# Two weight fronts in one transfer ahead of the first input block, and the order of the opening products

### What is the reference?

```python
h = rms_norm(x, norm_mix_g)
proj = h @ w_in                      # x: 1024 x 1024
q, k, v, z, xbc, dt_raw, g_att, g_ssm = split(proj)
xbc = silu(causal_conv(xbc, conv_w) + conv_b)   # 3072 columns
y = ssd_scan(xs, dt, A, B, C) + d_skip * xs     # then the gate, norm and w_o_ssm
o_att = window_attention(q, k, v, ...)
x = x + merged(o_att, y) @ w_out
x = x + peer(rms_norm(x, norm_ffn_g), ...)      # top-k retrieval of experts
x = x + (p @ w_ple) * sigmoid(rms_norm(x, norm_ple_g) @ w_ple_gate)
```

### Which lines change?

The first quarters of both tiles become one array, laid out on the host, and come in one transfer of 256 KB, the first on the queue, into a place that a later buffer uses. ScalarE and VectorE split both with one instruction each, before the input. TensorE's order in a block changes. GpSimd's first three loads wait for input block 2.

```diff
-        front_in = [sem(f"front_in{b}") for b in range(RAW)]
-        front_high, front_low = sem("front_high"), sem("front_low")
+        fronts = conv[:, 0, 0:2 * FRONT * P].rearrange("p (n c) -> p n c", n=2)
+        front_in, front_high, front_low = sem("front_in"), sem("front_high"), sem("front_low")
...
+            sp.dma_start(conv[:, 0, 0:2 * FRONT * P], a["w_fronts"]).then_inc(front_in, 16)
             for k in range(KD):
...
                 sp.dma_start(staging[:, k % DEPTH, :], a["x_t"][k * P:(k + 1) * P, :]).then_inc(a_in[k % DEPTH], 16)
-                if k == 0:
-                    for n in two:
-                        load_part(n, slice(0, FRONT * P), front_in)
                 if 1 <= k <= 2:
-                    load_part(k - 1, slice(FRONT * P, D), raw_in)
+                    load_back(k - 1)
...
         def _(pool):
+            pool.wait_ge(a_in[2], 16)
             for dst, what in ((rel_bias[:], "rel_bias"), (onehot, "bucket_onehot"), (unseen, "unseen")):
...
+                def split_there(what, front, n, k):
+                    if k == 0:
+                        pe.wait_ge(front, 1)
+                    elif k == FRONT:
+                        pe.wait_ge(what, n + 1)
                 for k in range(KD):
-                    if k == 0:
-                        pe.wait_ge(front_high, 1)
+                    split_there(high, front_high, 0, k)
                     pe.wait_ge(a_high, k + 1)
-                    if k == FRONT:
-                        pe.wait_ge(high, 1)
                     multiply_block(0, k, w_hi, h_hi, k == 0, False)
+                    split_there(low, front_low, 0, k)
+                    multiply_block(0, k, w_lo, h_hi, False, False)
+                    split_there(high, front_high, 1, k)
+                    multiply_block(1, k, w_hi, h_hi, k == 0, False)
                     pe.wait_ge(a_low, k + 1)
-                    multiply_block(0, k, w_hi, h_lo, False, False)
-                    if k == 0:
-                        pe.wait_ge(front_low, 1)
-                    if k == FRONT:
-                        pe.wait_ge(low, 1)
-                    mm = multiply_block(0, k, w_lo, h_hi, False, k == KD - 1)
+                    mm = multiply_block(0, k, w_hi, h_lo, False, k == KD - 1)
                     if k == KD - 1:
                         mm.then_inc(product, 1)
                     if k == KD - 2:
                         rel_rows()
-                    if k == 0:
-                        pe.wait_ge(front_low, 2)
-                    if k == FRONT:
-                        pe.wait_ge(low, 2)
-                    multiply_input(1, k)
+                    multiply_block(1, k, w_hi, h_lo, False, False)
+                    split_there(low, front_low, 1, k)
+                    mm = multiply_block(1, k, w_lo, h_hi, False, k == KD - 1)
+                mm.then_inc(product, 1)
...
-            def split_front(n):
-                act.wait_ge(front_in[n], 16)
-                act.activation(w_hi[:, n, 0:FRONT * P], w_raw[:, n, 0:FRONT * P], ACT.Copy).then_inc(front_high, 1)
+            def split_fronts():
+                act.wait_ge(front_in, 16)
+                act.activation(w_hi[:, :, 0:FRONT * P], fronts, ACT.Copy).then_inc(front_high, 1)
...
                 act.activation(rstd_col[:], const.ones[:, 0:BLOCKS], ACT.Copy)
+                split_fronts()
                 act.wait_ge(gain_in, 16)
                 for k in range(KD):
...
-                    if k == 0:
-                        split_front(0)
-                        split_front(1)
...
+            def split_fronts():
+                dve.wait_ge(front_high, 1)
+                dve.tensor_tensor(w_lo[:, :, 0:FRONT * P], fronts, w_hi[:, :, 0:FRONT * P].bitcast(F32), ALU.subtract
+                                  ).then_inc(front_low, 1)
...
             def split_input():
+                split_fronts()
                 dve.wait_ge(gain_in, 16)
                 for k in range(KD):
...
-                    if k == 0:
-                        for n in two:
-                            split_part(n, slice(0, FRONT * P), front_high, front_low)
...
+def first_columns(w, n, count):
+    return w[:n * P, :count].reshape(n, P, count).transpose(1, 0, 2).reshape(P, n * count)
...
+        "w_fronts": first_columns(w_xbc, 2, KD // 4 * P),
```

More of the change, by code:

```diff
@@ L355, in load, with load_back @@
                 sp.dma_start(w_raw[:, n % RAW, :], a["w_xbc"][n * P:(n + 1) * P, :]).then_inc(raw_in[n % RAW], 16)
-            def load_part(n, cols, arrived):
-                sp.dma_start(w_raw[:, n, cols], a["w_xbc"][n * P:(n + 1) * P, cols]).then_inc(arrived[n], 16)
+            def load_back(n):
+                back = slice(FRONT * P, D)
+                sp.dma_start(w_raw[:, n, back], a["w_xbc"][n * P:(n + 1) * P, back]).then_inc(raw_in[n], 16)
+            sp.dma_start(conv[:, 0, 0:2 * FRONT * P], a["w_fronts"]).then_inc(front_in, 16)
             for k in range(KD):
@@ L859, in split, with split_back @@
                                   ALU.subtract).then_inc(low, 1)
-            def split_part(n, cols, made, kept):
-                dve.wait_ge(made, n + 1)
-                dve.tensor_tensor(w_lo[:, n, cols], w_raw[:, n, cols], w_hi[:, n, cols].bitcast(F32), ALU.subtract).then_inc(kept, 1)
+            def split_fronts():
+                dve.wait_ge(front_high, 1)
+                dve.tensor_tensor(w_lo[:, :, 0:FRONT * P], fronts, w_hi[:, :, 0:FRONT * P].bitcast(F32), ALU.subtract
+                                  ).then_inc(front_low, 1)
+            def split_back(n):
+                back = slice(FRONT * P, D)
+                dve.wait_ge(high, n + 1)
+                dve.tensor_tensor(w_lo[:, n, back], w_raw[:, n, back], w_hi[:, n, back].bitcast(F32), ALU.subtract).then_inc(low, 1)
             def split_input():
+                split_fronts()
                 dve.wait_ge(gain_in, 16)
@@ L871, in split_input @@
                                              ).then_inc(a_low, 1)
-                    if k == 0:
-                        for n in two:
-                            split_part(n, slice(0, FRONT * P), front_high, front_low)
                     if 1 <= k <= 2:
-                        split_part(k - 1, slice(FRONT * P, D), high, low)
+                        split_back(k - 1)
                     if k >= 1:
@@ L2428, in shared_arrays @@
     order = np.arange(Q_HEADS).reshape(KV_HEADS, HEADS_PER_KV)[:, list(HEAD_ORDER)].reshape(-1)
+    w_xbc = stationary_tiles(np.concatenate([xs, b, c], axis=1)[:, conv_order])
     mix = [np.concatenate([k, v], axis=1), q, z, g_ssm, g_att, one["w_o_ssm"], one["w_o_attn"], one["w_out"]]
@@ L2434, in shared_arrays @@
         "ffn_gain_row": one["norm_ffn_g"],
-        "w_xbc": stationary_tiles(np.concatenate([xs, b, c], axis=1)[:, conv_order]),
+        "w_xbc": w_xbc,
+        "w_fronts": first_columns(w_xbc, 2, KD // 4 * P),
         "w_dt": by_partition(dt).reshape(P, KD * SSM_HEADS),
```

### What did one profiled run look like?

How to read it: one execution, slowest core, us unless ns; L and a number is a source line. 1 busy time by engine, 2 the same in 40 slices (tenths; PEclk the granted TensorE clock), 3 DMA queues, 4 the chain that set the end, 5 groups by cost and what they waited for, 6 DMA issues and landing times.

```text
span 888.8 us, 10273 instructions; the slowest of 8 cores (882.7 to 888.8 us)
## 1 busy us (share of the span) xinstructions
PE 761.9 (86%) x3074; PEld 503.4 (57%) x3074; DVE 576.7 (65%) x1012; ACT 290.8 (33%) x511; POOL 212.4 (24%) x190
## 2 busy tenths in 40 slices
PE   8999999999999999999995677775977687767777
PEld 7687888888888767557772233242424243222335
DVE  5688677675766668767948655655656455675554
ACT  7343322212213068668612121311212121321523
POOL 0323310200200000000012444244433343434360
PEclk9999999999999999999996899799898888878899
DMA  7651244210200599999999999999999999999992
GB/s 234 158 166 48 73 142 125 72 43 30 72 24 1 186 295 324 335 297 296 297 335 326 312 328 340 333 319 334 331 333 328 340 326 341 337 325 329 336 334 79
DMA packets 36086, 212.93 MB, mean 240 GB/s; under 512 B 5072, under 2 KB 6960, under 8 KB 14400
## 3 DMA queue, kind: packets, MB, share of 16 engines
q0 software_dynamic: 20448, 138.04, 47.1%
q1 hardware_dynamic: 15440, 74.23, 26.2%
q10 hardware_dynamic: 144, 0.00, 0.0%
HBM read 211.69 MB, written 0.57 MB: 239 GB/s over the span
## 4 chain that ended last, share of the span: by engine, by line
PE 53%; DMA 23%; DVE 11%; issue 7%; ACT 3%; POOL 2%; DVEq 0%; ACTq 0%; POOLq 0%; SPq 0%
DMA peer_rows<-in_peer_uv,peer_expert 19%; PE prefix_odd_banks L472 11%; PE banks L472 11%; PE peer_expert_acc L2021 10%; PE banks L1283 3%; DVE peer_rows L2244 3%; DMA peer_rows<-in_peer_u_v,peer_expert 3%; PE prefix_sums L640 3%; PE prefix_turn L601 2%; POOL peer_rows L1899 2%; PE banks L503 2%; PE banks L1307 2%; PE banks L1309 1%; PE banks L1308 1%; DVE prefix_conv L906 1%
## 5 line engine op out<-in xcount | busy, mean ns | idle before, releaser
L2021 PE MATMUL peer_expert_acc<-peer_rows,peer_diagonal 128*128 128x512 f32 x480 | 249.0, 678 | 97.9 <-ACT peer_diagonal L2113 97.9
L1899 POOL DMA_INDIRECT peer_rows<-in_peer_uv,peer_expert x120 | 145.0, 1208 | 457.7 <-DVE peer_expert L2188 228.2
L2021 PEld LDWEIGHTS peer_expert_acc<-peer_rows,peer_diagonal 128*128 128x128 f32 x480 | 101.9, 219 | 237.5 <-issue 237.5
L2244 DVE SCALAR_TENSOR_TENSOR peer_rows<-peer_rows,peer_h 128x1024 f32<-128x1024 f32 x128 | 155.2, 1225 | 110.8 <-DMA peer_rows<-in_peer_uv,peer_expert 103.1
L2106 ACT ACTIVATE peer_hidden<-peer_hidden 128x4 f32<-128x4 f32 (+1 forms) x44 | 9.0, 204 | 285.1 <-DVE peer_rows L2244 285.1
L472 PE MATMUL banks<-split_input,prefix_w_hi 128*128 128x512 f32 x320 | 89.2, 399 | 1.7 <-ACT prefix_w_hi L715 1.2
L472 PE MATMUL prefix_odd_banks<-split_input,prefix_w_hi 128*128 128x512 f32 x320 | 89.4, 401 | 0.0
L906 DVE SCALAR_TENSOR_TENSOR prefix_conv<-prefix_padded,prefix_taps,prefix_conv 128x1024 f32<-128x1024 f32 x60 | 81.6, 1360 | 6.3
L472 PEld LDWEIGHTS prefix_odd_banks<-split_input,prefix_w_hi 128*128 128x128 f32 x320 | 59.6, 188 | 15.7 <-issue 2.0
L472 PEld LDWEIGHTS banks<-split_input,prefix_w_hi 128*128 128x128 f32 x320 | 59.0, 188 | 16.6 <-issue 3.2
L472 PE MATMUL prefix_odd_banks<-split_input,prefix_w_lo 128*128 128x512 f32 x160 | 50.3, 395 | 0.0
(11 more groups left out here) (393 smaller groups left out, 1144.2 us busy)
## 6 DMA issues: line engine op xcount, KB each, us to landing
stream<-in_w_stream SPq DMA_DIRECT2D x38, 1024.0 KB, 11.9
prefix_w_raw<-in_w_xbc SPq DMA_DIRECT2D x18, 512.0 KB, 3.5
fifth<-in_w_stream SPq DMA_DIRECT2D x8, 1024.0 KB, 6.9
prefix_staging<-in_x_t SPq DMA_DIRECT2D x8, 512.0 KB, 6.4
prefix_staging<-in_w_xbc SPq DMA_DIRECT2D x4, 512.0 KB, 11.8
prefix_staging<-scratch_own_sum POOLq DMA_DIRECT2D x4, 512.0 KB, 5.1
early_chunk<-in_w_stream SPq DMA_DIRECT2D x1, 2048.0 KB, 12.0
peer_rows<-in_peer_uv,peer_expert POOLq DMA_INDIRECT x120, 11.3
```

The costliest lines, as they stand in the source:

```text
L1899: pool.indirect_dma_start(rows[:, r, :], None, a["peer_uv"], bass.IndirectOffsetOnAxis(ap=expert[:, slot:slot + 1], axis=0)).then_inc(gath ...
L2021: mm = pe.matmul(expert_acc[:, half, :], diagonal[:, slot % DIAGONALS, :], rows[:, slot % RING, D + half * HALF:D + (half + 1) * HALF], st ...
L2244: dve.scalar_tensor_tensor(out=u, in0=u, scalar=1.0, in1=h[:], op0=ALU.mult, op1=ALU.mult, accum_out=hidden[:, slot:slot + 1]).then_inc(do ...
```

### How fast was the old version?

| | us |
|---|---|
| median of 3 runs | 909.3 |
| lowest and highest | 906.21 and 912.65 |
| the profiled execution's own time | 890.42 |
| its span, slowest of 8 cores | 888.8 |
| spans of the 8 cores | 882.7 to 888.8 |
| TensorE busy | 761.9 (86%) |
| VectorE busy | 576.7 (65%) |
| ScalarE busy | 290.8 (33%) |

### Faster or slower?

Slower: a run takes 1.9% more time than it did.

| | kernel before | changed kernel |
|---|---|---|
| median of 23 runs each | 908.97 us | 907.03 us |
| lowest | 887.95 us | 905.28 us |
| ratio to before, 95% interval | | 1.0187 (1.0173 to 1.0201) |
| the profiled execution's own time | 890.42 us | 907.66 us |
| its span, slowest core | 888.8 us | 906.1 us |

The two ways to read this disagree: by the medians the changed kernel is 1.9 us shorter, by the ratio 1.9% longer. The ratio counts only runs within 1.5% of the fastest one of the same kernel: for the kernel before those near 890 us, for the changed kernel those near 907 us (906.9 / 1.0187 = 890.2 us).

What follows compares the result with a forecast made beforehand. The opening was taken to wait for transfers, then TensorE, whose holes bound the gain. Savings of 0.56 us and 0.4 us, about 1.0 us of 909.3 us, gave 908.4 us, range 902 to 914 us.

Steps and rivals of the forecast that it cites:

- No change within 1%, 908.4 us: Whole kernel: 908.4 us, no measurable change; chance 0.89 within 1%, 0.06 faster and 0.05 slower by over 1%.
- the base, one level at 909.3 us: Whole kernel before the change: 909.3 us, with earlier runs spread from 906.21 to 912.65 us.
- About 0.56 us from the earlier first product: Opening: TensorE's first product starts once block 0 is scaled, at 9.13 us against 9.69 us, saving about 0.56 us.
- The risk that was named, block 0 behind the fronts: Opening: 256 KB of fronts queued ahead delay block 0, ScalarE and VectorE begin about 1.5 us later; about 911 us.
- 0.4 us from the order: Opening: high-part products for both tiles go before the first with the input's rest, covering 0.4 us of waits for VectorE.
- The total of 1.0 us: Opening: earlier first product plus covered waits for VectorE, together about 1.0 us, 0.11% of 909.3 us.
- What the opening saves does pass to the end: From opening to kernel end: a shift of the opening carries through, since TensorE carries the prefix that follows.
- A shift of GpSimd's loads: Opening: putting off three small loads may let the gain land sooner, at most the rest of the 1.2 us hole.
- the first hole: Opening: TensorE's 1.2 us wait for the fronts, between the end of its warm-up and its first product.

### Why was the prediction right or wrong?

**The main cause of the measured 1.9% is the clock that was granted, on pairs of cores and for about 160 us at a time, and not the work of the opening.** In the changed kernel's profiled execution cores 6 and 7 ran at 0.81 of TensorE's full clock from about 15 to 176 us, and cores 2 and 3 from about 312 to 470 us; these four have spans of 902.1 to 906.1 us, the other four 881.5 to 885.4 us. The time is that of the slowest core, so one such stretch on any pair makes a step from about 889 to about 907 us. Both kernels were mostly on the upper step in the first comparison (13 of 23 runs of the kernel before, 18 of 23 of the changed one), but three runs of the kernel before were on the lower one, and the ratio 1.0187 sets those against the changed kernel's upper step. On like steps the means were 908.8 and 907.0 us, 0.2% less. When the same two kernels were timed in turn on three chips, the changed one had ratios of 0.9977, 0.9987 and 0.9986 (the last with an interval that reaches 1.0000).

The Trainium skill, page "TensorE: Matmul & The Clock Gate", section "Part 1: The HAM clock gate", tells of a limiter that sets the clock to 13/16 when three cores of a die run dense products, for the whole die and as long as the load lasts. The level agrees with the trace (0.81). The rest doesn't, and the measurement decides: in the trace cores 6 and 7 were at 0.81 while cores 4 and 5 of their die were at 1.00 with TensorE just as busy, and the clock came back at 176 us with TensorE still fully busy.

**No change within 1%, 908.4 us.** The median of the changed kernel was 907.03 us, and like against like it is 0.1 to 0.2% shorter, so the direction was right, and so was that the saving stays far within 1%. The step that failed is the base, one level at 909.3 us, and the range built on it. The prediction took 909.3 us as one level with a scatter of 906 to 913 us. The page before showed an execution of 890.42 us, shorter than each of the three timed ones and at a clock of 1.00 in every stretch up to 460 us. That is a second level of the same kernel, 19 us away, some ten times the gain in question. The prediction allowed for no comparison across the two, and the measured ratio of 1.0187 is one.

**About 0.56 us from the earlier first product.** This term was close to nothing. The mean start of the first product over the eight cores was 9.00, 8.93 and 8.80 us in three profiles of the kernel before, and 8.60, 8.96, 8.74 and 9.14 us in four of the changed one: 8.9 us in the mean of either. The risk that was named, block 0 behind the fronts, ate it. In the profiles of the first comparison, on half of the cores of the kernel before ScalarE scaled block 0 near 4.7 us and then waited for the fronts (until 7.80 us on core 0); with the change it scaled block 0 there at 6.8 to 7.2 us, with the fronts ready, and the first product came at 8.53 us in the mean of these four, against 8.44 us. On the other four it came at 8.66 us against 9.55 us. The prediction read only the slowest core, one of those four, with the latest first product of all eight (9.69 us).

**0.4 us from the order: products that don't need the input's rest (what rounding leaves of it, made by VectorE) ahead of the first that does.** This term was two to three times too small. With the order of products undone alone, VectorE took out the first finished tile 0.8 us later, and the stretch from TensorE's first product to the square sums, its next work behind the opening products, was 1.2 us longer; the times of the whole kernel, 888.63 and 888.76 us, don't separate the two orders. This stretch took 25.2, 25.6 and 25.8 us in the three profiles of the kernel before (mean of the cores). In the four of the changed one it took 23.4 us, for the same products, leaving out cores 6 and 7 where their clock had fallen. So nearly the whole saving, 1.8 us or more, lies behind the first product, where the prediction had 0.4 us. Two things hid it. The list of waits gave 0.4 us for the core that was read, but core 0 of the same execution had 1.9 us, and the mean of the eight was 1.0 us. And the list understates a hole. On the core that was read (start, length, instruction, idle time listed):

```profile
9.69 0.71 PE L472 MATMUL banks<-split_input,prefix_w_hi 128*128 128x512 f32 x2 [1.22 <-ACT prefix_w_hi L715]
10.66 0.70 PE L472 MATMUL banks<-split_input,prefix_w_hi 128*128 128x512 f32 x2 [0.26 <-DVE split_input L869]
...
18.86 0.63 PE L472 MATMUL banks<-split_input,prefix_w_hi 128*128 128x512 f32 x2
19.66 0.70 PE L472 MATMUL banks<-split_input,prefix_w_hi 128*128 128x512 f32 x2 [0.17 <-DVE split_input L869]
20.20 0.63 PE L472 MATMUL banks<-split_input,prefix_w_lo 128*128 128x512 f32 x2
```

Without a wait, one pair of products starts 0.47 us behind the other, although each is shown with a length of 0.63 us: products overlap. The pair at 19.66 us starts 0.80 us behind the one at 18.86 us, so it is 0.33 us late, and the list has 0.17 us. The one at 10.66 us starts 0.97 us behind the first, for which the changed kernel needs 0.55 us, so it is 0.42 us late, and the list has 0.26 us. A third delay of 0.20 us, near 16 us, is not in the list at all. Together that is 0.95 of the 1.1 us by which this core's stretch (24.4 us) was longer than the same core's in the changed kernel (23.3 us).

What the order doesn't explain, 0.5 to 0.9 us, came with the other parts of the change. On the core that was read, ScalarE scaled input block 1 at 10.60 us before and at 8.74 us after, since the splits of the fronts no longer stand between blocks 0 and 1; that this is the reason was read from the two traces and not tested alone.

**The total of 1.0 us.** Measured: 1.7 us at the first finished tile (43.0 and 41.3 us; 43.2 and 41.5 us, 43.3 and 41.6 us on two more chips), and 1.8 us at the end on the like step. On one chip the ratio of 0.9977 is 2.0 us of 890.05 us; on two more it was 1.2 us. What the opening saves does pass to the end, as was said. That the total is within a factor of two is partly luck: one of its two terms was worth next to nothing and the other two to three times its size.

**A shift of GpSimd's loads** was given at most the rest of the first hole. It was never undone alone, and its share stays open.

**Open:** whether the changed opening makes the early fall of the clock likelier. In two of four profiles of the changed kernel cores 6 and 7 fell to 0.81 at about 15 us (for 160 us in one, for 16 us in the other), in none of three profiles of the kernel before, and in none of the four of variants of either (shorter or longer warm-up, the old order of products). In the first comparison cores 6 and 7 were above 895 us in 21 of 23 executions of the changed kernel, and all but three of the kernel before were on the upper steps too, on cores that are not known. Filling the hole of the kernel before with warm-up did not bring the fall on, but on a chip where the changed kernel didn't have it either. Against such an effect speaks that in the later runs on three chips 5 of 36 executions of the changed kernel and 12 of 105 of the kernel before were above 900 us. If it is an effect, it costs about 1.5 us on two cores where it lasts 16 us, and 20 us where it lasts 160 us. No execution with a stretch of 160 us was profiled again, so this wasn't settled.

### What carries over to other kernels?

Before a change of 1 us is priced or judged, look whether the times of the kernel lie on one level: a profiled execution 16 us under the lowest of three timed ones says that they don't, and then only times on the same step of the same chip can be compared. The bound on what an opening can give is the length of the stretch less its products, taken on all cores; the list of waits of one core showed a quarter of it, and of a single hole half to two thirds. A small load put ahead of a larger one delays it: here the weight fronts were split early, but the first product came no earlier in the mean, and what was gained lay behind it, half of it or more by the order of the products.

### What did the runs show of the hardware?

- The 0.81 clock took cores in pairs (2 and 3 from about 312 to 470 us, 6 and 7 from about 15 to 176 us), not alone and not by die, and it left cores 6 and 7 while TensorE stayed fully busy.
- The mean clock of a core doesn't tell what a fall costs. In the changed kernel's profiled execution core 2 had 0.917 and a span of 902.1 us. In an execution of the kernel before of 891.11 us, on the first of the three chips, cores 4 and 5 had 0.917 and 0.922 and spans of 888.4 and 889.5 us. Where their low stretch lay was not profiled.
- The same code took 890.05, 894.73 and 895.25 us on three chips, medians of 23 to 29 runs. On the second of them the clock of all eight cores was low in short stretches from 310 to 440 us; on the third it was 1.00 from the start to 460 us, and what makes its 5 us was not found.
- A hole of 2.9 us did cost clock. On the second chip the front landed late on core 3 of the kernel before, and TensorE's clock was at 0.50 (1.2 GHz) from about 11.5 to 14.9 us before it came back to 2.4 GHz (start, length, instruction):

```profile
10.83 1.47 PE L472 MATMUL banks<-split_input,prefix_w_hi 128*128 128x512 f32 x4 [2.90 <-ACT prefix_w_hi L715]
12.10 1.05 PE L472 MATMUL banks<-split_input,prefix_w_lo 128*128 128x512 f32 x2
12.95 1.91 PE L472 MATMUL prefix_odd_banks<-split_input,prefix_w_hi 128*128 128x512 f32 x4
14.66 0.75 PE L472 MATMUL prefix_odd_banks<-split_input,prefix_w_lo 128*128 128x512 f32 x2
15.25 1.09 PE L472 MATMUL banks<-split_input,prefix_w_hi 128*128 128x512 f32 x4
```

Four products took 1.91 us there and 1.09 us behind it. Of the holes of 0.6 to 1.9 us in the changed kernel with the shorter warm-up none did this on the first chip, nor one of 2.3 us on the third, nor one of 2.11 us on core 1 of this same execution; in the changed kernel with the old order of products one core did, behind holes of 1.26 and 0.70 us. The Trainium skill, page "TensorE: Matmul & The Clock Gate", section "Part 1: The HAM clock gate", tells of a clock at half speed that an idle TensorE falls to; the trace agrees, with 0.50 behind this hole.

- A listed idle time is not needed for the clock to drop to half. Core 6 of the changed kernel, already at 0.81, was at 0.53 from 38 to 40 us, with TensorE busy for all of 32 to 44 us.
